# Attention: output scaling, norm and half-product copy moved from VectorE to ScalarE and Pool

### Which function is being tuned?

```python
def diff_attention(...):            # stage A: 4 heads, two score maps each, value width 128
    def block(qb, pb):
        sc = jnp.einsum('bqmhd,bkmhd->bmhqk', qb, ka).astype(jnp.float32) * scale
        dist = jnp.abs(pb[:, :, None] - positions[:, None, :]).astype(jnp.float32)
        sc = sc - (slopes[None, :, None, None] * dist[:, None])[:, None]
        p = jax.nn.softmax(sc, axis=-1)
        attn = p[:, 0] - lam * p[:, 1]
        return jnp.einsum('bhqk,bkhe->bqhe', attn.astype(va.dtype), va)
    oa = sweep_query_blocks(block, qa, positions)
    oa = rms_norm(oa, out_g) * (1.0 - lam_init)

def latent_attention(...):          # stage B: 8 heads, key width 96, value width 64
    def block(qb):
        sc = jnp.einsum('bqhd,bkhd->bhqk', qb, k).astype(jnp.float32) * scale
        p = jax.nn.softmax(sc, axis=-1)
        return jnp.einsum('bhqk,bkhe->bqhe', p.astype(v.dtype), v)
```

### Which lines change?

The scaling of A into o4 and, in B, the copy of the left half of the product and the scaling into `out` are made by ScalarE. The norm of A and the four slices of `out`, now followed by one product with the gain over all 512 columns, are made by Pool. ScalarE's scaling of a tile's first head waits until Pool has read all of the previous tile's o4 (`scaled`). In B the reciprocal is taken ahead, by VectorE, in `sum_b`, and TensorE's wait for `o` stands before the product with V instead of before the product back.

```diff
+                pool.wait_ge(L["ready"], 1)
                 with pool.Fori(0, T) as t:
+                    pool.wait_ge(A["sq"], done(U_A * t + U_A))
+                    pool.wait_ge(A["rs"], done(t))
+                    pool.sem_inc(L["gate"], 1)
+                    nc.gpsimd.tensor_scalar(var, ssq, 1.0 / A_VDIM, EPS, ALU.mult, ALU.add).then_inc(A["var"], 1)
                     pool.wait_ge(A["var"], done(t + 1))
+                    pool.wait_ge(A["scaled"], done(A_HEADS * t))
                     nc.gpsimd.tensor_tensor(rs, var, neg_half[:], ALU.pow).then_inc(A["rs"], 1)
+                    pool.wait_ge(A["rs"], done(t + 1))
+                    pool.wait_ge(A["sent"], landed(t))
+                    pool.sem_inc(L["gate"], 1)
+                    for i in range(A_HEADS):
+                        v = slice(i * P, (i + 1) * P)
+                        nc.gpsimd.tensor_scalar(out[:, v], o4[:, v], rs[:, i:i + 1], None, ALU.mult).then_inc(A["scaled"], 1)
+                    pool.wait_ge(A["scaled"], done(A_HEADS * t + A_HEADS))
+                    nc.gpsimd.tensor_tensor(out[:].rearrange("p (h w) -> p h w", h=A_HEADS), out[:].rearrange("p (h w) -> p h w", h=A_HEADS),
+                                            go[:].rearrange("p (a w) -> p a w", a=1).to_broadcast([P, A_HEADS, A_VDIM]),
+                                            ALU.mult).then_inc(A["out"], 1)
...
                     pe.wait_ge(B["sum"], done(n - 1))
-
+                    pe.wait_ge(B["o"], done(n - 1))
                     for b in range(T):
...
                     pe.wait_ge(B["sum"], done(n + 1))
-                    pe.wait_ge(B["o"], done(n - 1))
                     nc.tensor.matmul(PO[h % 2][:, 2 * P:2 * P + B_VDIM], o_sum[h % 2], fold[:], start=True, stop=True,
...
-                def sq_a(t, h):
+                def o_a(t, h):
 
                     n = U_A * t + h
                     act.wait_ge(A["pv"], done(n + 1))
+                    act.wait_ge(A["scaled"], done(A_HEADS * t))
+                    nc.scalar.activation(o4[:, h * P:(h + 1) * P], PO[h % 2][:, 0:P], ACT.Copy, scale=rc[:, 2 * h:2 * h + 1])\
+                      .then_inc(A["o"], 1)
+
+                def sq_a(t, h):
+
+                    n = U_A * t + h
                     act.wait_ge(A["o"], done(n + 1))
                     act.wait_ge(A["var"], done(t))
                     act.wait_ge(A["sq"], done(n))
                     nc.scalar.activation(dist_junk, o4[:, h * P:(h + 1) * P], ACT.Square, accum_out=ssq[:, h:h + 1]).then_inc(A["sq"], 1)
...
-                sweep(act, [(2, pt(A, U_A)), (0, exp_a), (0, dist_a), (3, sq_a)], U_A, T, peel_last=True)
+                sweep(act, [(2, pt(A, U_A)), (3, o_a), (0, exp_a), (0, dist_a), (3, sq_a)], U_A, T, peel_last=True)
...
-                sweep(act, [(2, hi_b), (0, exp_b)], U_B, T)
+
+                def left_b(t, h):
+
+                    n = U_B * t + h
+                    act.wait_ge(B["pv"], done(n + 1))
+                    act.wait_ge(B["back"], done(n - 1))
+                    nc.scalar.activation(o_sum[h % 2], PO[h % 2][:, 0:P], ACT.Copy).then_inc(B["left"], 1)
+
+                def o_b(t, h):
+                    n = U_B * t + h
+                    act.wait_ge(B["back"], done(n + 1))
+                    act.wait_ge(B["den"], done(n + 1))
+                    if h % 4 == 0:
+                        act.wait_ge(B[f"sent{h // 4}"], landed(t))
+                    nc.scalar.activation(out[:, h * B_VDIM:(h + 1) * B_VDIM], PO[h % 2][:, 2 * P:2 * P + B_VDIM], ACT.Copy,
+                                         scale=rc[:, h:h + 1]).then_inc(B["o"], 1)
+                act.wait_ge(A["sent"], landed(T))
+                sweep(act, [(4, left_b), (2, hi_b), (5, o_b), (0, exp_b)], U_B, T)
...
-                def o_a(t, h):
-                    n = U_A * t + h
-                    k = 2 * h
-                    dve.wait_ge(A["pv"], done(n + 1))
-                    dve.wait_ge(A["out"], done(4 * t))
-                    nc.vector.tensor_scalar(o4[:, h * P:(h + 1) * P], PO[h % 2][:, 0:P], rc[:, k:k + 1], None, ALU.mult)\
-                      .then_inc(A["o"], 1)
-
-                def norm_a(t, h):
-
-                    if h < U_A - 1:
-                        return
-                    dve.wait_ge(A["sq"], done(U_A * t + U_A))
-                    dve.wait_ge(A["out"], done(4 * t))
-                    nc.vector.tensor_scalar(var, ssq, 1.0 / A_VDIM, EPS, ALU.mult, ALU.add).then_inc(A["var"], 1)
-
-                def out_a(t, h):
-                    if h < U_A - 1:
-                        return
-                    dve.wait_ge(A["rs"], done(t + 1))
-                    dve.wait_ge(A["sent"], landed(t))
-                    for i in range(A_HEADS):
-                        v = slice(i * P, (i + 1) * P)
-                        nc.vector.scalar_tensor_tensor(out=out[:, v], in0=o4[:, v], scalar=rs[:, i:i + 1], in1=go[:],
-                                                       op0=ALU.mult, op1=ALU.mult).then_inc(A["out"], 1)
...
-                sweep(dve, [(0, sub_a), (1, comb), (4, out_a), (3, o_a), (3, norm_a)], U_A, T)
+                sweep(dve, [(0, sub_a), (1, comb)], U_A, T)
...
+                def sum_b(t, h):
+
                     n = U_B * t + h
-                    dve.wait_ge(B["back"], done(n + 1))
-                    dve.wait_ge(B["o"], done(n))
-                    nc.vector.reciprocal(rc[:, h:h + 1], sm[:, h:h + 1]).then_inc(L["pads"], 1)
-                    dve.wait_ge(L["pads"], n + 1)
-                    if h % 4 == 0:
-                        dve.wait_ge(B[f"sent{h // 4}"], landed(t))
-                    nc.vector.tensor_scalar(out[:, h * B_VDIM:(h + 1) * B_VDIM], PO[h % 2][:, 2 * P:2 * P + B_VDIM], rc[:, h:h + 1],
-                                            None, ALU.mult).then_inc(B["o"], 1)
-
-                def sum_b(t, h):
-
-                    n = U_B * t + h
-                    dve.wait_ge(B["pv"], done(n + 1))
-                    dve.wait_ge(B["back"], done(n - 1))
-                    nc.vector.tensor_copy(o_sum[h % 2], PO[h % 2][:, 0:P]).then_inc(L["half"], 1)
-                    dve.wait_ge(L["half"], n + 1)
+                    dve.wait_ge(B["exp"], done(n + 1))
+                    dve.wait_ge(B["o"], done(n - 7) if not isinstance(t, int) or t else 1)
+                    nc.vector.reciprocal(rc[:, h:h + 1], sm[:, h:h + 1]).then_inc(B["den"], 1)
+                    dve.wait_ge(B["left"], done(n + 1))
                     nc.vector.tensor_tensor(o_sum[h % 2], PO[h % 2][:, P:2 * P], o_sum[h % 2], ALU.add).then_inc(B["sum"], 1)
...
-                sweep(dve, [(0, max_b), (5, o_b), (4, sum_b), (2, lo_b)], U_B, T)
+                sweep(dve, [(0, max_b), (4, sum_b), (2, lo_b)], U_B, T)
```

More of the change, by code:

```diff
@@ L1163, in sems @@
             return {n: flags.enter_context(nc.semaphore(prefix + n)) for n in names.split()}
-        L = sems("a_", "k_a0 k_a1 k_a2 k_a3 v_a k_b v_b k_c v_c pads half small_in consts pos lam ready gate dve act")
-        A = sems("aa_", "q_in0 q_in1 q_in2 q_in3 s dist sub0 bias exp0 exp1 comb tr pt pv sq o var rs out sent")
-        B = sems("ab_", "q_in0 q_in1 q_in2 q_in3 v_hi v_lo s bias exp tr pt lo pv sum back o sent0 sent1")
+        L = sems("a_", "k_a0 k_a1 k_a2 k_a3 v_a k_b v_b k_c v_c small_in consts pos lam ready gate dve act")
+        A = sems("aa_", "q_in0 q_in1 q_in2 q_in3 s dist sub0 bias exp0 exp1 comb tr pt pv sq o var rs scaled out sent")
+        B = sems("ab_", "q_in0 q_in1 q_in2 q_in3 v_hi v_lo s bias exp tr pt lo pv left sum den back o sent0 sent1")
         C = sems("ac_", "q_in0 q_in1 q_in2 q_in3 s sub bias exp den tr pt pv o sent0 sent1 esk")
@@ L1238, in send_a @@
                 def send_a(t):
-                    sp.wait_ge(A["out"], done(4 * t + 4))
+                    sp.wait_ge(A["out"], done(t + 1))
                     sp.dma_start(tile_of(D["o"][:, 0:OUT_W], t), out[:]).then_inc(A["sent"], 16)
@@ L1311, in _ @@
             def _(pool):
-                pool.sem_inc(A["rs"], CREDIT)
+                for n in ("var", "rs", "scaled", "out"):
+                    pool.sem_inc(A[n], CREDIT)
                 nc.gpsimd.memset(neg_half[:], -0.5).then_inc(L["consts"], 1)
@@ L1475, in _ @@
             def _(act):
-                for X, names in ((A, ("dist", "exp0", "exp1", "pt", "sq")), (B, ("exp", "pt")), (C, ("exp", "pt", "esk"))):
+                for X, names in ((A, ("dist", "exp0", "exp1", "pt", "sq", "o")), (B, ("exp", "pt", "left", "o")), (C, ("exp", "pt", "esk"))):
                     for n in names:
@@ L1509, in pt @@
                     return fn
+                def o_a(t, h):
+                    n = U_A * t + h
+                    act.wait_ge(A["pv"], done(n + 1))
+                    act.wait_ge(A["scaled"], done(A_HEADS * t))
+                    nc.scalar.activation(o4[:, h * P:(h + 1) * P], PO[h % 2][:, 0:P], ACT.Copy, scale=rc[:, 2 * h:2 * h + 1])\
+                      .then_inc(A["o"], 1)
```

(21 more changed lines are left out.)

### Where does the old version spend its time?

The page is one execution under the profiler, slowest core; times in us unless marked ns, Lnnn a source line. Parts: engine busy times, 40 slices in busy tenths (PEclk is TensorE's granted clock), DMA queues, the critical chain, the costliest instruction groups (busy, mean ns, idle before and its releaser), DMA issues. The chain is left out here.

```text
span 2161.0 us, 31719 instructions
## 1 busy us (share of the span) xinstructions
PE 1958.9 (91%) x10106; PEld 1637.8 (76%) x10106; DVE 1357.2 (63%) x2061; ACT 1089.5 (50%) x1542; POOL 161.1 (7%) x158
## 2 busy tenths in 40 slices
PE   7999999999998898899979779998059999999997
PEld 7877777888886777688869668887048888888885
DVE  4346544120003887899965543443989999999994
ACT  4355544221112776566657611110147888888784
POOL 3300002000000000000000000000011211111110
PEclk9999999999998999999999899999579999999998
DMA  4146578343521532101144343331469999999993
GB/s 156 36 110 177 142 191 241 117 137 105 221 72 58 176 92 73 34 32 39 40 148 137 99 155 117 133 119 69 165 226 393 398 395 398 388 399 397 400 395 96
DMA packets 210005, 393.18 MB, mean 182 GB/s; under 512 B 32616, under 2 KB 111720, under 8 KB 209264
## 3 DMA queue, kind: packets, MB, share of 16 engines
q1 hardware_dynamic: 205184, 374.98, 49.1%
q0 software_dynamic: 4752, 17.30, 3.1%
HBM read 317.21 MB, written 75.01 MB: 181 GB/s over the span
## 5 line engine op out<-in xcount | busy, mean ns | idle before, releaser
L2450 DVE TENSOR_TENSOR e_lo<-raw,e_hi 128x1024 fp32r<-128x1024 f32 x384 | 463.5, 1267 | 34.8 <-ACT e_hi L2404 32.9
L2404 ACT ACTIVATE e_hi<-raw 128x1024 fp32r<-128x1024 f32 x384 | 389.2, 1066 | 46.8 <-PE Gps L2342 17.6
L786 DVE TENSOR_TENSOR WL<-w_raw,WH 128x1024 fp32r<-128x1024 f32 (+1 forms) x52 | 61.9, 1193 | 250.1 <-ACT WH L576 250.1
L1025 PE MATMUL PB<-WH,hT_hi 128*128 128x512 f32 x448 | 174.3, 389 | 0.0
L1026 PE MATMUL PB<-WL,hT_hi 128*128 128x512 f32 x448 | 174.3, 389 | 0.0
L1027 PE MATMUL PB<-WH,hT_lo 128*128 128x512 f32 x448 | 174.3, 389 | 0.0
L671 ACT ACTIVATE p_out<-PB 128x512 f32<-128x512 f32 x64 | 38.3, 598 | 248.2 <-PE PB L1027 229.5
L957 PE MATMUL PB<-hT_hi,WH 128*128 128x512 f32 (+1 forms) x368 | 122.7, 394 | 7.0 <-ACT nstat L665 5.0
L1396 PE MATMUL PS<-kb,q 96*128 96x512 f32 x384 | 105.6, 411 | 9.7 <-ACT e L1528 8.5
L959 PE MATMUL PB<-hT_lo,WH 128*128 128x512 f32 (+1 forms) x368 | 113.3, 368 | 0.0
L961 PE MATMUL PB<-hT_hi,WL 128*128 128x512 f32 (+1 forms) x368 | 112.5, 366 | 0.0
(11 more groups left out here) (330 smaller groups left out, 4393.4 us busy)
## 6 DMA issues: line engine op xcount, KB each, us to landing
raw<-in_w_exp_gate SPq DMA_DIRECT2D x128, 512.0 KB, 5.5
raw<-in_w_exp_up SPq DMA_DIRECT2D x128, 512.0 KB, 6.8
raw<-in_w_exp_down SPq DMA_DIRECT2D x128, 512.0 KB, 5.9
w_raw<-in_w_in SPq DMA_DIRECT2D x47, 512.0 KB, 4.9
s_sig<-p_out SPq DMA_DIRECT2D x48, 256.0 KB, 2.0
msig<-s_sig SPq DMA_DIRECT2D x48, 256.0 KB, 3.0
q<-s_qa SPq DMA_DIRECT2D x32, 256.0 KB, 4.2
q<-s_qc SPq DMA_DIRECT2D x32, 256.0 KB, 2.7
```

Of the source, the lines that this page charges most:

```text
L1025: nc.tensor.matmul(bank, top, WH[:, w, cols], start=(k == 0), stop=False)
L2404: nc.scalar.activation(e_hi[s % SPLIT][:], raw[(KT + SLOTS * j + s) % RAW][:], ACT.Copy).then_inc(S["w_hi"], 1)
L2450: nc.vector.tensor_tensor(e_lo[s % SPLIT][:], raw[at][:], e_hi[s % SPLIT][:].bitcast(F32), ALU.subtract)\
```

### How fast was the old version?

| what | value |
|---|---|
| time of the profiled execution | 2162.81 us |
| its span | 2161.0 us |
| PE busy, whole span | 1958.9 us (91%) |
| DVE busy | 1357.2 us (63%) |
| ACT busy | 1089.5 us (50%) |
| POOL busy | 161.1 us (7%) |
| stage A, 705 to 862 us: PE, DVE, ACT, POOL busy | 137.80, 135.63, 112.53, 7.06 us |
| stage B, 1000 to 1100 us: PE, DVE, ACT busy | 98.78, 93.38, 61.73 us |
| PE instructions in 1000 to 1100 us (24 to a unit of B) | 664 |
| start of sub m=0 (L1613) in two units of A | 816.86, 821.37 us |
| mean of L1640 / L1658 / L1518 (A) | 347 / 346 / 298 ns |
| four slices of L1658 at 852.78 | 1.14 us |
| mean of L1697 / L1689 / L1685 / L1699 (B) | 282 / 284 / 163 / 291 ns |
| first V split on VectorE (L1710) | starts 867.32, 2.07 us after it could, released by DMA s_o<-out |

### What was predicted before the run?

VectorE, almost without a gap, was taken to bound the first stage, and the 3.50 us loop through PTr the second. Terms -2 + 5 + 2 - 5 = 0 gave about 2163 us, range 2153 to 2172 us.

### Did it help?

Run time went up by 1.4%.

| kernel | median, us | against before (95% interval) |
|---|---|---|
| before | 2161.72 (2158.89 to 2164.55, 4 runs) | |
| after | 2191.56 (2190.87 to 2193.82, 4 runs) | 1.0142 (1.0127 to 1.0157) |

The change makes the kernel 29.8 us slower. The profiled execution of after has a span of 2190.3 us, 29.3 us more than before.

What follows compares the result with a forecast made beforehand.

Steps and rivals of the forecast that it cites:

- A new wait of ScalarE for Pool: First stage: ScalarE's next-tile scaling waits for Pool's four slices; exponential 0.3 to 1.2 us later, 7 times, +5 us.
- The strongest way to the other side: First stage: Pool's slices cost 1 us each or more, ScalarE waits 3 us longer per tile, 2183 us; slower 0.25.
- Plain units: First stage: scaling moved from VectorE to ScalarE gains 0.1 us in each of about 20 plain units, -2 us.
- Handover: Change of stage: last tile's output leaves about 2 us later and VectorE's split of V waits for it, +2 us.
- Second stage: Second stage: VectorE loses 0.56 us of work per unit; 0.08 us gained for each of 64 units, -5 us.
- the loop through PTr: Second stage: transpose, high half, low half, next transpose through one buffer, 3.50 us, untouched; units fall from 3.61 towards it.

### Why was the prediction wrong?

The forecast was 2163 us within 2153 to 2172; the change measured 2191.56 us, 29.8 us slower. The main cause, shown by undoing it alone: in the first stage ScalarE's scaling of a tile waits until Pool has read the previous tile's o4, 26.1 us in seven tiles, and TensorE, idle for 5.5 us behind six of these waits, falls to its lower clock. With two o4 buffers, all of the moved work in its new place and only that wait gone, the kernel took 2154.6 us. With the wait left and TensorE kept busy through it by 18 extra products a tile, it took 2181.1 us.

The distance tile is made once per tile of 128 queries, so the time between its starts is the length of a tile. Its line in each of the four kernels (shortest, median and longest duration in ns, first and last start), in the order of the table below, and the mean of the six tile lengths between, with the starts from the timelines:

```profile
L1491 ACT ACTIVATE dist<-pos_k,neg_pos x7: 1133/1137/1139, 704.0 to 832.1; 128x1024 f32<-128x1024 f32 x7
L1507 ACT ACTIVATE dist<-pos_k,neg_pos x7: 1133/1136/1143, 702.4 to 857.1; 128x1024 f32<-128x1024 f32 x7
L1511 ACT ACTIVATE dist<-pos_k,neg_pos x7: 1137/1141/1142, 701.6 to 824.7; 128x1024 f32<-128x1024 f32 x7
L1513 ACT ACTIVATE dist<-pos_k,neg_pos x7: 1135/1138/1144, 702.4 to 846.9; 128x1024 f32<-128x1024 f32 x7
```

| kernel | first and last start, us | us per tile |
|---|---|---|
| before | 703.98, 832.07 | 21.35 |
| after | 702.40, 857.11 | 25.79 |
| two o4 buffers | 701.63, 824.74 | 20.52 |
| TensorE kept busy | 702.38, 846.95 | 24.10 |

The work as moved, without the wait, is worth -0.83 us per tile (20.52 - 21.35); the wait +3.58 (24.10 - 20.52; the profile puts 26.1 / 7 = 3.73 on it); the clock +1.69 (25.79 - 24.10). They add up to +4.44 us per tile, 26.6 us over the six; the last tile, which holds the seventh wait and the last slow stretch of TensorE, adds 4.5 us, and the first distance tile came 1.6 us earlier, which makes the 29.5 us of the stage.

Point by point:

- **A new wait of ScalarE for Pool, forecast at +5 us in all.** This step failed, by its size: the mechanism was the right one, but the wait came to 26.1 us. The prediction took four slices on Pool at 1.3 to 2.2 us, from the number of elements and a guessed fixed part of up to 0.15 us. A slice of 128x128 took 0.60 us, a fifth to a quarter of the 2.5 to 3.1 us that Pool needs for 128x1024, at an eighth of the columns; and the first slice of a tile took 1.68 us, since it started together with VectorE's combination. Four took 3.42 us. Where VectorE was idle, after the last tile, four took 2.35 us, so 1.07 us per tile is this collision. The exponential behind the wait was forecast 0.3 to 1.2 us later than in the old kernel. It came 2.7 us later, counted from the end of the last square (3.04 us before, 826.75 to 829.79; 5.75 us after, 822.35 to 828.10). And the old 3.04 us held 1.09 us of waiting for VectorE: with the work moved and two buffers it was 1.91 us (820.57 to 822.48), so that the wait for Pool cost 3.8 us there.
- **The clock was not in the sum.** The forecast priced the wait only by what ScalarE starts later. TensorE's gap of 5.54 us was followed by a granted clock of 0.50, scores of 3.78 us instead of 2.34, and a late copy to pT. That is 10.5 us, more than a third of the loss. The Trainium skill (TensorE: Matmul & The Clock Gate, HAM oscillation — how this bites in real kernels) describes the same pattern for a matmul kernel that waits for data between its tiles, so that each next tile starts at the lower clock; the trace agrees, with 0.50 here behind the gap and 1.00 in the kernel that filled it.
- **The strongest way to the other side: slices of 1 us or more, 3 us more wait per tile, 2183 us.** This was the way it went, with slices of 0.86 us on average (3.42 / 4) and 3.6 us of wait. Without the clock its time was nearly right: 2181.1 us was measured with TensorE kept busy. The stated range ended at 2172.
- **Plain units gain 0.1 us each, -2 us in all.** About half of that. Between the starts of VectorE's second subtraction in the four units of a tile and the next one lay 4.70, 4.50, 5.81 and 6.35 us before, and 4.43, 4.63, 4.50 and 6.71 us with two buffers. The first two are the plain ones and gain 0.14 us together, about 1 us in seven tiles. It may be that ScalarE's 0.36 us of scaling, which stands right before the exponential, takes the place that VectorE's 0.35 us gave up; no run separates this. The larger gain, 1.31 us, lies between third and fourth unit, where VectorE used to wait for the last square and then to make the norm, and now does neither. The forecast did not count it. With the 0.36 us lost behind the fourth unit, a tile is 1.1 us shorter (0.83 us in the mean of six, as in one of them the clock fell, 0.79 from 764 to 772 us). In the trace with two buffers the first stage ends 9.2 us earlier than before, while the handover (+3.1) and the second stage (-3.1) cancel; so the first stage is what makes that kernel the faster one, by 7.4 us in the medians.
- **Handover, forecast at +2 us.** +3.1 us measured: four slices and a product on Pool end 5.65 us after the last square, VectorE's slices ended 2.46 us after it, and the split of V waits for that store. With the four slices made as one product, the handover cost 2.2 us more than before.
- **Second stage, forecast at -5 us and held by the loop through PTr.** Right in kind, 3.1 us in the trace: 3.59 to 3.54 us per unit (226.1 and 223.05 us over 63). VectorE had 208.72 us of work in the stage before and 176.93 after, but the round of transposes, high half and low half takes 3.53 us, where it took 3.50. The second stage changed alone took 2160.07 us against 2162.02, ratio 0.9991 (0.9982 to 1.0001).

### What carries over to other kernels?

Before an engine's work is moved to a slower one that is idle, follow the buffer it reads: who overwrites it, and how soon. Here Pool, 7% busy before and 9% after, set the pace of four engines through one single-buffered tile of 2 KB per partition, and a second buffer turned 29.8 us lost into 7.4 us won. Price many small instructions on Pool by what one takes, not by elements (four slices 3.42 us, one product over the same columns 1.04 us). And where a wait leaves TensorE idle for several microseconds, look at the granted clock behind it and add what it costs: here 1.69 us per tile on top of a wait of 3.58.

### What did the runs show of the hardware?

- Pool's operations that read SBUF and VectorE's combination of two SBUF tiles hold each other up, and the one that starts later pays. When both started at 824.32, Pool's slice took 1.68 us instead of 0.60 and the combination kept its 1.28. When a Pool product was 0.05 us ahead, the combination took 2.07 us and the product its usual 1.04; Pool's next product, behind the combination, took 2.14 instead of 1.26. When a slice of 0.60 us was 0.04 us ahead, in the kernel with two buffers, the combination took only 1.40 us and the next slice 1.32, so it did not wait for the whole of the first slice. The Trainium skill (SBUF — State Buffer, Who interferes with whom) says that a VectorE instruction with two SBUF inputs contends with a GpSimd instruction that reads SBUF, and that the order of issue decides who blocks. The traces agree in both orders.
- A Pool scaling of 128x128 by a column took 0.60 us, a Pool product of 128x512 with the scale spread over the columns 1.04 us, and the like product with the gain spread over the heads, made in place, 1.26 us.
- TensorE at the lower clock took 3.78 us for eight 512-column products of the scores, against 2.34 us at full clock in the same place (VectorE's releases included).
- The same gap of TensorE was not always followed by the lower clock. Behind the six gaps of 5.5 us the scores were slow each time (3.54 to 3.78 us); behind six gaps of 3.1 us, with Pool's slices as one product, three times (2.82 to 3.22 us, else 2.34 to 2.35); behind the last six gaps of 1.7 us, with two buffers, once (3.08 us at 765.10); with TensorE kept busy and gaps of 1.5 us, never.
